# One silu for a pair's four attention gate tiles, moved into the step of the next pair's weight folds

## The chip, the cores and the metric

The kernel runs on the 8 NeuronCores of one Trainium2 chip, one batch element on each core; the cores share nothing but the chip. The time is the device time of the slowest core, in microseconds (us). Before the change it is 1130.06 us (median of three runs, 1128.65 to 1184.15).

## The reference

Each core computes two layers on x of 2048 positions by 1024 channels, and a final norm. The first layer is a gated short convolution. The second is stick-breaking attention with 16 heads of 64 channels, which the kernel takes as 8 pairs of heads:

```
h = modulated_norm(x, ...)
q, z = split(h @ w_qz, 2)            # k, v come from a second norm and w_kv
s = (q . k) / 8, for keys before the query only
a = sigmoid(s_j) * prod over later keys of (1 - sigmoid(s))
o = a @ v
o = o * silu(z)                      # the gate: silu(z) = z * sigmoid(z)
x = x + gate * (o @ w_out)
```

The change touches how `silu(z)` is computed and when; all the rest is computed as before.

## The kernel before

**Stages.** The convolution layer runs until about 370 us. Then a front stage makes k, q, v and z of pair 0, and the attention follows, from 431 us to the end at 1127 us. From step 136 on, the output projection and the final norm are mixed in.

**Units and steps.** A query tile has 512 positions, a key block 256. One (pair, query tile, key block) is a unit; a pair has 2 + 4 + 6 + 8 = 20 units, 160 in all. Pairs 0 to 5 come one after the other (unit u belongs to pair u // 20); the query tiles of pairs 6 and 7 alternate. The first two units of a query tile lie on the diagonal and are masked, the first of these has half its columns. The programs of all engines are written as one loop over steps s = -5 to 161, and in step s each engine handles several units at different stages:

- TensorE (PE): the second sum matmul of unit s (L684, here SL), a . v of unit s-1 (L696, AV), the first sum matmul of unit s+1 (L705, U), then the tasks of the step, then q . k of unit s+5 (L723, QK; L729 the mask).
- ScalarE (ACT): P of unit s (L862, an exp of the sums), L of unit s+1 (L867, a logarithm), first tasks, E of unit s+4 (L877, an exp of the scores), second and main tasks.
- VectorE (DVE): for units s+3 and s+2 the minimum (L1089) and D (L1093), first tasks, F (L1100), A of unit s (L1105, waits for P of unit s), second tasks, T (L1111), and after a query tile's last unit the product with its gate (L1117).

An engine executes its list strictly in order. SL of unit s waits for P of unit s, U of unit s+1 for L of unit s+1, QK for E of the unit before (the scores have one set of four banks), P of unit s+1 for U.

**Tasks.** A planner (class `Plan`) hangs the projections of the next pair but one into the steps. A task has parts; part 0 goes into a step's main list, later parts into the first and second lists of the following steps, one each. `k`, `q`, `v` and `z` of one tile of 512 positions have 8 (v: 32) matmuls on PE as part 0 (L617, L626) and an eviction from the one free bank as part 1: k on DVE (L973), q on ACT (L830), v on DVE (L980), z on DVE (L963). While pair n is in attention, the 16 tiles of pair n+1 are projected, one task a step, from the pair's first step on, so the last three steps of a pair have no projection.

`z` has four parts more. ScalarE's functions here are Exp and Ln, which share one function table; Silu is in another. So silu is put together from three activations with a float32 buffer `ez` (L834 Exp, L837 Ln, L840 Exp, each 128x512) and a product on DVE (L967).

`prep` of the next pair makes biases on PE (L605, L610), copies them (L950, L951) and then multiplies the pair's 8 weight blocks by per-channel factors on DVE, two instructions of 128x256 (L956) a part, in eight parts. In this kernel it stands after the eighth tile of a pair, in step 8 of its 20 steps, counted from 0.

## Time and profile before

| | us |
|---|---|
| median of the runs | 1130.06 |
| the profiled execution | 1128.94 |
| its span on the slowest core (3) | 1127.4 |
| PE busy in the span | 966.5 (86%) |
| DVE busy | 902.6 (80%) |
| ACT busy | 778.7 (69%) |
| GpSimd busy | 99.7 (9%) |

The span is the time from the first to the last instruction of one core, so 1.5 us of the profiled execution's time lie around it. The busy shares are means over stages that differ: in the convolution layer ACT is busy for less than half the time, in the attention between 526 and 921 us for 95%. Which engine sets the pace of a stretch is read from windows of it, below.

### The profile page before, as it was taken

The page shows a single profiled execution, that of the slowest core. Times are in us where ns is not written, and L with a number is a line of the kernel's source. Part 1 is how long each engine was busy: PE and PEld are TensorE (multiplying, and loading weights), DVE is VectorE, ACT ScalarE, POOL GpSimd, SP SyncE. Part 2 cuts the span into 40 slices and gives each one's busy share as a digit, 9 for nine tenths or more (in the row PEclk, how much of TensorE's full clock was granted, in tenths as well). Part 3 has the DMA queues.
Part 4 walks back from the last instruction along what each step waited for, and adds up shares of the span by engine and source line. Part 5 has one row for each costly group of instructions (what it writes and reads, how often), then busy time and mean ns, then how long its engine had stood idle before and what let it go on. Part 6 is the DMA issues. An engine that isn't in the chain of part 4 may idle for free.

```text
span 1127.4 us, 19272 instructions; the slowest of 8 cores (1119.2 to 1127.4 us)
## 1 busy us (share of the span) xinstructions
PE 966.5 (86%) x6112; PEld 410.3 (36%) x6112; DVE 902.6 (80%) x1531; ACT 778.7 (69%) x935; POOL 99.7 (9%) x111
## 2 busy tenths in 40 slices
PE   0379979899899878888998989989989999888886
PEld 0035434344344434423433433434334344332222
DVE  0653778888656555999999999999999999978786
ACT  0225424325545326999999999999999999976793
POOL 0024102111165000000000000000000000000000
PEclk9689989989999989989999999999999999998898
DMA  8979973564040012020002010020020020103114
GB/s 209 230 186 177 231 220 113 179 195 149 1 76 1 1 19 38 1 38 1 1 1 38 2 33 7 1 38 1 2 38 1 1 38 1 20 1 76 38 38 149
DMA packets 27490, 73.13 MB, mean 65 GB/s; under 512 B 2176, under 2 KB 2176, under 8 KB 27392
## 3 DMA queue, kind: packets, MB, share of 16 engines
q1 hardware_dynamic: 19904, 48.83, 14.5%
q0 software_dynamic: 7488, 23.07, 12.2%
q8 instruction: 52, 0.85, 0.3%
q14 instruction: 46, 0.38, 0.1%
HBM read 84.47 MB, written 8.39 MB: 82 GB/s over the span
## 4 chain that ended last, share of the span: by engine, by line
PE 53%; ACT 14%; DVE 13%; issue 11%; DMA 7%; SPq 1%; DVEq 0%; ACTq 0%
PE ps L655 12%; PE ps L617 9%; PE ps L562 5%; PE ps L696 5%; PE ps L705 4%; PE ps L568 4%; ACT scratch_sb L877 4%; DMA xT_sb<-modT 4%; PE ps L723 4%; ACT scratch_sb L862 4%; PE ps L684 4%; DMA xn_sb<-modT 3%; PE ps L626 3%; PE ps L729 2%; ACT scratch_sb L867 2%
## 5 line engine op out<-in xcount | busy, mean ns | idle before, releaser
L877 ACT ACTIVATE scratch_sb<-ps 128x2048 bf16<-128x2048 f32 (+1 forms) x160 | 275.2, 1720 | 37.8 <-PE ps L729 19.5
L617 PE MATMUL ps<-xn_sb,wch_sb 128*128 128x512 bf16 x768 | 185.0, 385 | 24.1 <-DVE scratch_sb L980 9.1
L1105 DVE TENSOR_TENSOR scratch_sb<-scratch_sb 128x2048 bf16<-128x2048 bf16 (+1 forms) x160 | 177.6, 1110 | 4.0 <-ACT scratch_sb L862 3.7
L655 PE MATMUL ps<-xn_sb,scratch_sb 128*128 128x512 bf16 x768 | 176.5, 380 | 0.0
L862 ACT ACTIVATE scratch_sb<-ps 128x1024 bf16<-128x1024 f32 (+1 forms) x160 | 152.3, 952 | 19.1 <-PE ps L705 18.2
L867 ACT ACTIVATE scratch_sb<-scratch_sb 128x1024 bf16<-128x1024 bf16 (+1 forms) x160 | 158.5, 991 | 0.0
L1089 DVE TENSOR_SCALAR scratch_sb<-scratch_sb 128x2048 bf16<-128x2048 bf16 (+1 forms) x160 | 101.4, 634 | 29.4 <-ACT scratch_sb L877 29.1
L617 PEld LDWEIGHTS ps<-xn_sb,wch_sb 128*128 128x128 bf16 x768 | 73.8, 99 | 119.6 <-issue 41.5
L723 PE MATMUL ps<-scratch_sb 64*128 64x512 bf16 (+1 forms) x640 | 91.6, 364 | 21.0 <-ACT scratch_sb L877 21.0
L655 PEld LDWEIGHTS ps<-xn_sb,scratch_sb 128*128 128x128 bf16 x768 | 74.8, 98 | 89.3 <-issue 2.0
L1111 DVE TENSOR_TENSOR scratch_sb<-scratch_sb 128x1024 bf16<-128x1024 bf16 (+1 forms) x160 | 100.6, 629 | 0.3
L1093 DVE TENSOR_TENSOR scratch_sb<-scratch_sb 128x1024 bf16<-128x1024 bf16 (+1 forms) x160 | 100.7, 629 | 0.1
L705 PE MATMUL ps<-scratch_sb,cst_sb 128*128 128x512 bf16 (+1 forms) x320 | 91.1, 366 | 5.9 <-ACT scratch_sb L867 5.0
L696 PE MATMUL ps<-scratch_sb 128*64 128x512 bf16 (+1 forms) x640 | 94.1, 374 | 0.0
L684 PE MATMUL ps<-scratch_sb,cst_sb 128*128 128x512 bf16 (+1 forms) x256 | 71.0, 359 | 12.9 <-ACT scratch_sb L862 12.8
L655 PE MATMUL ps<-xn_sb,wch_sb 128*128 128x512 bf16 x256 | 63.9, 403 | 16.5 <-DVE xn_sb L920 16.0
L806 ACT ACTIVATE scratch_sb<-ps,scratch_sb 128x512 f32<-128x512 f32 x32 | 22.0, 687 | 71.7 <-PE ps L655 71.6
L898 DVE SCALAR_TENSOR_TENSOR xn_sb<-xn_sb,scratch_sb 128x1024 f32<-128x1024 f32 x40 | 52.1, 1314 | 21.9 <-DMA xn_sb<-modT 21.8
L457 POOL TENSOR_TENSOR scratch_sb<-scratch_sb 128x512 f32<-128x512 f32 x32 | 46.0, 1436 | 236.1 <-ACT scratch_sb L814 236.1
L768 ACT ACTIVATE scratch_sb<-xT_sb 128x512 bf16<-128x512 f32 x64 | 35.4, 620 | 44.1 <-DVE xT_sb L936 22.1
L626 PE MATMUL ps<-wch_sb,xn_sb 128*128 128x128 bf16 x1024 | 62.8, 220 | 0.3
L626 PEld LDWEIGHTS ps<-wch_sb,xn_sb 128*128 128x128 bf16 x1024 | 59.2, 98 | 8.8 <-issue 6.1
(92 smaller groups left out, 1168.1 us busy)
## 6 DMA issues: line engine op xcount, KB each, us to landing
xn_sb<-modT SPq DMA_DIRECT2D x40, 512.0 KB, 4.6
xT_sb<-modT SPq DMA_DIRECT2D x24, 512.0 KB, 13.8
wch_sb<-wB POOLq DMA_DIRECT2D x16, 512.0 KB, 6.8
xT_sb<-xT SPq DMA_DIRECT2D x3, 2048.0 KB, 27.0
scratch_sb<-wA POOLq DMA_DIRECT2D x12, 512.0 KB, 13.0
outT<-xT_sb SPq DMA_DIRECT2D x3, 2048.0 KB, 9.8
wch_sb<-wA POOLq DMA_DIRECT2D x4, 512.0 KB, 12.2
xT_sb<-xT POOLq DMA_DIRECT2D x4, 512.0 KB, 5.8
```

The source lines that it names most:

```text
L617: m = e.matmul(bank(t), lhsT=wch[:, buf, kc, g * 128:(g + 1) * 128], rhs=xn[:, t.tt, kc, :], start=(kc == 0), stop=(kc == 7))
L626: m = e.matmul(bank(t)[:, ii * 128:(ii + 1) * 128], lhsT=xn[:, t.tt, kc, k0:k0 + 255:2], rhs=wch[:, buf, kc, 128:256], start=(kc == 0), st ...
L655: i = e.matmul(ps[:, (4 * k + gi) % 6, :], lhsT=WCH(j)[:, kc, g * 128:(g + 1) * 128], rhs=xn[:, tt, kc, :], start=(kc == 0), stop=(kc == 7))
L684: e.matmul(ps[:, 4 + hh, c0_of(u):TT], lhsT=SL, rhs=DLb[:, u % NL, hh, c0_of(u):TT], start=False, stop=True, skip_group_check=True)
L696: i = e.matmul(ps[hs, 6, c0_of(u):TT], lhsT=Vt[:, jh % 2, 2 * b + par, hs], rhs=Xb[:, u % NX, par, hh, c0_of(u):TT], start=first(u) and pa ...
L705: i = e.matmul(ps[:, 4 + hh, c0_of(u):TT], lhsT=U, rhs=DLb[:, u % NL, hh, c0_of(u):TT], start=first(u), stop=True, skip_group_check=True)
L723: i = e.matmul(ps[:, 2 * par + hh, c0_of(u):TT], lhsT=kT[hs, jh % 2, k0:k0 + 255:2], rhs=qT[hs, jh % 2, qt * TT + c0_of(u):(qt + 1) * TT], ...
L862: e.activation(out=Pb[:, u % 2, :, c0:TT], in_=ps[:, 4:6, c0:TT], func=AF.Exp, scale=-1.0).then_inc(s_P, 1)
L867: e.activation(out=DLb[:, u % NL, :, c0:TT], in_=DLb[:, u % NL, :, c0:TT], func=AF.Ln, bias=1.0, scale=1.0).then_inc(s_L, 1)
L877: e.activation(out=Xb[:, u % NX, :, :, c0:TT].rearrange("p a b c -> p (a b) c"), in_=ps[:, 0:4, c0:TT], func=AF.Exp, scale=0.125).then_inc ...
L1089: e.tensor_scalar(out=X, in0=X, scalar1=EMAX, scalar2=None, op0=ALU.min).then_inc(s_min, 1)
L1105: e.tensor_tensor(out=Xs, in0=Xs, in1=Pb[:, s % 2, None, :, c0s:TT].to_broadcast([128, 2, 2, TT - c0s]), op=ALU.mult).then_inc(s_A, 1)
```

## The change

The three activations, the product and the clamp of z at -60 go. The eviction of a z tile now writes z plus bias as float32 into room that is free at that time: for tiles 0 and 1 the place of the next pair's gate, for tiles 2 and 3 a buffer `zz`. When all four tiles of the pair are there, ScalarE runs Silu over two tiles at a time, two instructions of 128x1024 for the pair (`gates`). It does so in part 2 of the next pair's `prep`, after E of that step; in the same part VectorE folds all 16 weight pieces, which were spread over eight parts. `prep` moves behind the fourth z tile, and the order of a pair's last five tasks becomes z3, prep, k3, q3, v3. Thus it comes in step 13 of the pair, counted from 0, with part 2 in step 14 (steps 8 and 9 for pair 0, whose attention starts with five tasks done). Pair 0's own silu is a task at the end of the front stage, pair 7's four tiles take two tasks with one instruction each, in steps 124 and 133. These are nine places in all.

ScalarE's program then has 841 activations in place of 921, and 32 table loads in place of 14: at each of the nine places Silu's table is loaded, and the table of Exp and Ln again behind it.

```diff
...
@@ -44,10 +45,12 @@
     return [(no, c) for no, k0 in SQUARES.items() for c in {0: (0, 1, 2, 3), 1: (4, 5, 6, 7)}.get(k - k0, ())]
 
 
+SILUS = {0: {3: 0}, 7: {1: 0, 3: 2}}
+SILU_COUNT = lambda jh, tt: 2 * jh + tt // 2 + 1
+
 EMAX = 2.0 ** 31
 WO_STEPS, OUTS_EARLY = 3, 9
 
-ZMIN = -60.0
 BIG = 2.0 ** 30
 
 
@@ -66,7 +69,6 @@
     **{("prep", i): ["fold"] * 2 for i in range(2, 10)},
     ("k", 0): ["pj"], ("q", 0): ["pj"], ("v", 0): ["pj"], ("z", 0): ["pj"],
     ("k", 1): ["kev"], ("q", 1): ["qev"], ("v", 1): ["vev"], ("z", 1): ["zb"],
-    ("z", 2): ["ez"], ("z", 3): ["zl"], ("z", 4): ["zs"], ("z", 5): ["zg"],
     ("out", 0): ["out"], ("out", 1): ["xb"],
     ("sq", 0): ["sq"] * 3, ("sq", 1): ["sq"] * 3, ("sq", 2): ["sq"] * 2,
     ("fin", 0): ["st"] * 8, ("fin", 1): ["ln", "rst"], ("fin", 2): ["fx"] * 3, ("fin", 3): ["fx"] * 3, ("fin", 4): ["fx"] * 2,
@@ -121,7 +123,7 @@
                 need.append(("v", jh, b // 2))
                 self.chain_of[s - 1] = chain
                 if b == 0:
-                    need.append(("z", jh, qt))
+                    need.append(("silu", jh, min(t for t in SILUS[jh] if t >= qt)) if jh in SILUS else ("prep", jh + 1, 0))
             if s + 5 < n:
                 jh, qt, b = units[s + 5]
                 need += [("k", jh, b // 2), ("q", jh, qt)]
@@ -154,15 +156,21 @@
         if jh == 0:
             self.add(ready, Task("prep", 0, nsteps=10))
         order = [(kind, tt) for tt in range(NTT) for kind in "kqvz"]
-        if jh == 7:
+        if 0 < jh < 7:
+            order[12:] = [("z", 3), ("k", 3), ("q", 3), ("v", 3)]
+        elif jh == 7:
 
             order[:8] = [("k", 0), ("q", 0), ("z", 0), ("k", 1), ("q", 1), ("v", 0), ("z", 1), ("v", 1)]
         for i, (kind, tt) in enumerate(order):
             if jh == 7:
                 ready = 116 if kind != "v" else 122
-            self.add(ready, Task(kind, jh, tt, nsteps=6 if kind == "z" else 2, after=[self.task[("prep", jh, 0)]] if i == 0 else ()))
-            if i == 7 and 0 < jh < 7:
-                self.add(ready, Task("prep", jh + 1, nsteps=10))
+            self.add(ready, Task(kind, jh, tt, nsteps=2, after=[self.task[("prep", jh, 0)]] if i == 0 else ()))
+            if kind == "z" and tt in SILUS.get(jh, ()):
+                zs = [self.task[("z", jh, t)] for t in range(SILUS[jh][tt], tt + 1)]
+                self.add(ready, Task("silu", jh, tt, jo=SILUS[jh][tt], bank=False, after=zs))
+            if i == 12 and 0 < jh < 7:
+                zs = [self.task[("z", jh, t)] for t in range(NTT)]
+                self.add(ready, Task("prep", jh + 1, nsteps=3, after=zs))
         if jh + 2 < 8:
             self.add(ready, Task("load", jh + 2, bank=False))
         else:
...
@@ -189,6 +198,7 @@
         for i in range(8):
             begin[i].append(sums[i])
         begin[11].append(norm)
+        begin[22] = [silu]
         for i in range(24):
             self.advance(self.front)
             for t in begin.get(i, ()):
...
@@ -408,6 +418,15 @@
         last = lambda u: units[u][2] == 0
         masked = lambda u: units[u][2] >= 2 * units[u][1]
         gate = lambda jh, qt: zg[:, jh, tl(qt)]
+
+        def z32pair(jh, t0):
+
+            if jh == 7 or t0 == 2:
+                return zz
+            return zg[:, jh + 1, :].bitcast(F32).rearrange("p (a b) -> p a b", a=2)
+
+        z32 = lambda jh, tt: z32pair(jh, tt // 2 * 2)[:, tt % 2, :]
+        z32_free = lambda jh, tt: 2 * jh + tt // 2 if jh == 7 else 2 * jh if tt >= 2 else 0
         BG = ps[:, 7, :]
         bank = lambda t: ps[:, t.bankno, :]
 
@@ -818,6 +837,12 @@
                     squares(no, [c], sq)
             rsqrt(6, rstd[:, 0, :])
 
+            def gates(jh, t0, t1):
+                w.wait_ge(s_zb, 4 * jh + t1)
+                for tt in range(t0, t1, 2):
+                    e.activation(out=zg[:, jh, tt * TT:(tt + 2) * TT].rearrange("p (a b) -> p a b", a=2), in_=z32pair(jh, tt),
+                                 func=AF.Silu).then_inc(s_zg, 1)
+
             def part(items):
                 for t, i in items:
                     buf = t.jh % 2
@@ -829,15 +854,10 @@
                             w.wait_ge(s_qk, 20 * (t.jh - 1))
                         e.activation(out=qT[:, buf, tl(t.tt)], in_=bank(t), func=AF.Identity, bias=bias3[:, buf, 2:3],
                                      scale=1.0).then_inc(s_qev, 1)
-                    elif t.kind == "z" and i == 2:
-                        w.wait_ge(s_zb, t.at["zb"])
-                        e.activation(out=ez, in_=zb, func=AF.Exp, scale=-1.0).then_inc(s_ez, 1)
-                    elif t.kind == "z" and i == 3:
-                        w.wait_ge(s_ez, t.at["ez"])
-                        e.activation(out=ez, in_=ez, func=AF.Ln, bias=1.0, scale=1.0).then_inc(s_zl, 1)
-                    elif t.kind == "z" and i == 4:
-                        w.wait_ge(s_zl, t.at["zl"])
-                        e.activation(out=ez, in_=ez, func=AF.Exp, scale=-1.0).then_inc(s_zs, 1)
+                    elif t.kind == "silu":
+                        gates(t.jh, t.jo, t.tt + 1)
+                    elif t.kind == "prep" and i == 2 and t.jh >= 2:
+                        gates(t.jh - 1, 0, NTT)
                     elif t.kind == "sum" and i == 2:
                         squares(7, [t.jo], sq)
                     elif t.kind == "norm" and i == 0:
@@ -951,20 +971,15 @@
                         e.tensor_copy(out=vbias[:, buf, :], in_=bank(t)[:, 128:256]).then_inc(s_b3, 1)
                     elif t.kind == "prep" and i >= 2:
                         w.wait_ge(s_prep, 2 * t.jh + 2)
-                        kc = i - 2
-                        for (c0, c1, gm) in ((0, 256, GMKV), (256, 512, GMB)):
+                        for kc, (c0, c1, gm) in itertools.product(range(8) if t.jh >= 2 else (i - 2,), ((0, 256, GMKV), (256, 512, GMB))):
                             e.tensor_scalar(out=wch[:, buf, kc, c0:c1], in0=wch[:, buf, kc, c0:c1], scalar1=der[:, gm + kc:gm + kc + 1],
                                             scalar2=None, op0=ALU.mult).then_inc(s_fold, 1)
                     elif t.kind == "z" and i == 1:
                         w.wait_ge(s_pj, t.at["pj"])
                         w.wait_ge(s_b3, 2 * t.jh + 1)
-                        if t.at["zb"] > 1:
-                            w.wait_ge(s_zg, t.at["zb"] - 1)
-                        e.tensor_scalar(out=zb, in0=bank(t), scalar1=bias3[:, buf, 3:4], scalar2=ZMIN, op0=ALU.add, op1=ALU.max).then_inc(s_zb, 1)
-                    elif t.kind == "z" and i == 5:
-                        w.wait_ge(s_zb, t.at["zb"])
-                        w.wait_ge(s_zs, t.at["zs"])
-                        e.tensor_tensor(out=gate(t.jh, t.tt), in0=zb, in1=ez, op=ALU.mult).then_inc(s_zg, 1)
+                        if z32_free(t.jh, t.tt) > 0:
+                            w.wait_ge(s_zg, z32_free(t.jh, t.tt))
+                        e.tensor_scalar(out=z32(t.jh, t.tt), in0=bank(t), scalar1=bias3[:, buf, 3:4], scalar2=None, op0=ALU.add).then_inc(s_zb, 1)
                     elif t.kind == "k" and i == 1:
                         w.wait_ge(s_pj, t.at["pj"])
                         w.wait_ge(s_b3, 2 * t.jh + 1)
@@ -1113,7 +1128,7 @@
                 if 0 <= u < n and last(u):
                     jh, qt, b = units[u]
                     w.wait_ge(s_av, u + 1)
-                    w.wait_ge(s_zg, 4 * jh + qt + 1)
+                    w.wait_ge(s_zg, SILU_COUNT(jh, qt))
                     e.tensor_tensor(out=gate(jh, qt), in0=ps[:, 6, :], in1=gate(jh, qt), op=ALU.mult).then_inc(s_oz, 1)
 
             for jo in range(8):
```

Two places show it, on ScalarE and on VectorE. The names are those above; the lines of the changed kernel are shifted: P is L882, L is L887, E is L897, Silu L843; the minimum L1104, D L1108, F L1115, A L1120, T L1126, the copies of the biases L970 and L971, the folds L975, the eviction of k L988.

ScalarE before, steps 29 and 30 (pair 1 in attention), where two of the three activations of pair 2's tile z1 stand between the ones of the units:

```order
L862 ACTIVATE scratch_sb<-ps 128x1024
L867 ACTIVATE scratch_sb<-scratch_sb 128x1024
L837 ACTIVATE scratch_sb<-scratch_sb 128x512
L877 ACTIVATE scratch_sb<-ps 128x2048
L840 ACTIVATE scratch_sb<-scratch_sb 128x512
L862 ACTIVATE scratch_sb<-ps 128x1024
L867 ACTIVATE scratch_sb<-scratch_sb 128x1024
L877 ACTIVATE scratch_sb<-ps 128x2048
```

ScalarE with the change, steps 34 and 35, where the two silus of pair 2's gate stand between E of unit 38 and P of unit 35:

```order
L882 ACTIVATE scratch_sb<-ps 128x1024
L887 ACTIVATE scratch_sb<-scratch_sb 128x1024
L897 ACTIVATE scratch_sb<-ps 128x2048
L843 ACTIVATE scratch_sb<-scratch_sb 128x1024 x2
L882 ACTIVATE scratch_sb<-ps 128x1024
L887 ACTIVATE scratch_sb<-scratch_sb 128x1024
L897 ACTIVATE scratch_sb<-ps 128x2048
```

All single activations of 128x512 but q's eviction are gone, and P of unit 35 stands behind both silus (the table loads, which this list does not have, stand before the first silu and before P).

VectorE before, steps 29 to 31, from the copies of the biases to the third pair of folds:

```order
L950 COPY scratch_sb<-ps 128x4
L951 COPY scratch_sb<-ps 128x128
L1100 TENSOR_SCALAR scratch_sb<-scratch_sb 128x2x256
L1105 TENSOR_TENSOR scratch_sb<-scratch_sb 128x2048
L956 TENSOR_SCALAR wch_sb<-wch_sb,der_sb 128x256 x2
L1111 TENSOR_TENSOR scratch_sb<-scratch_sb 128x2x256
L1089 TENSOR_SCALAR scratch_sb<-scratch_sb 128x2048
L1093 TENSOR_TENSOR scratch_sb<-scratch_sb 128x2x256
L967 TENSOR_TENSOR scratch_sb<-scratch_sb 128x512
L956 TENSOR_SCALAR wch_sb<-wch_sb,der_sb 128x256 x2
L973 TENSOR_SCALAR scratch_sb<-ps,scratch_sb 128x512
```

VectorE with the change, the same place of `prep`, steps 34 and 35:

```order
L970 COPY scratch_sb<-ps 128x4
L971 COPY scratch_sb<-ps 128x128
L1115 TENSOR_SCALAR scratch_sb<-scratch_sb 128x1024
L1120 TENSOR_TENSOR scratch_sb<-scratch_sb 128x2048
L975 TENSOR_SCALAR wch_sb<-wch_sb,der_sb 128x256 x16
L1126 TENSOR_TENSOR scratch_sb<-scratch_sb 128x1024
L1104 TENSOR_SCALAR scratch_sb<-scratch_sb 128x2048
L1108 TENSOR_TENSOR scratch_sb<-scratch_sb 128x1024
L988 TENSOR_SCALAR scratch_sb<-ps,scratch_sb 128x512
L1115 TENSOR_SCALAR scratch_sb<-scratch_sb 128x1024
L1120 TENSOR_TENSOR scratch_sb<-scratch_sb 128x2048
```

The 16 folds are one block between A of unit 34 and T, and the product L967 is gone; the eviction of k3 and A of unit 35 come behind the block.

## Rows read from the trace of the kernel before

**Rows 1.** Span and mean granted TensorE clock of the slowest core.

```profile
core 3: 1127.4 us, clock 0.960
```

**Rows 2.** Windows: length, busy PE, PEld, DVE, ACT, POOL; clock, DMA, GB/s.

```profile
601.50:656.20 54.70, 51.20 (x389) 22.16 (x390) 53.50 (x102) 52.04 (x54) 0.00 (x0) 1.00 0.01 1
656.20:680.10 23.90, 20.73 (x141) 7.94 (x139) 22.88 (x37) 22.94 (x25) 1.06 (x2) 1.00 0.25 45
841.40:899.00 57.60, 54.35 (x404) 22.96 (x402) 56.63 (x106) 54.94 (x57) 0.00 (x0) 1.00 0.00 1
899.00:921.60 22.60, 22.60 (x155) 9.54 (x152) 20.97 (x37) 21.40 (x24) 2.11 (x4) 1.00 0.35 49
921.60:952.90 31.30, 30.62 (x249) 14.82 (x248) 29.88 (x53) 29.48 (x34) 0.00 (x0) 1.00 0.01 1
```

**Rows 3.** Waits, 604.2 to 682.8: waiter, releaser, us, times, longest.

```profile
PE ps L723 <- ACT scratch_sb L877: 2.6, 3, 1.3
PE ps L617 <- DVE scratch_sb L980: 1.4, 1, 1.4
PE ps L617 <- DVE scratch_sb L963: 0.9, 1, 0.9
```

**Rows 4.** Groups by line, whole span: busy us, mean ns, idle before.

```profile
L834 ACT ACTIVATE scratch_sb<-scratch_sb 128x512 f32<-128x512 f32 x32 | 20.4, 636 | 10.8 <-DVE scratch_sb L963 10.8
L967 DVE TENSOR_TENSOR scratch_sb<-scratch_sb 128x512 bf16<-128x512 f32 x32 | 21.8, 682 | 2.2 <-ACT scratch_sb L840 2.2
```

**Rows 5.** The same view for 604.2 to 682.8 us alone.

```profile
L956 DVE TENSOR_SCALAR wch_sb<-wch_sb,der_sb 128x256 bf16<-128x256 bf16 x16 | 3.8, 275 | 0.0
```

**Rows 6.** Timeline, ACT: start, length, engine, line; idle before in brackets.

```profile
657.09 1.05 ACT L867 ACTIVATE scratch_sb<-scratch_sb 128x1024 bf16<-128x1024 bf16 x1
658.04 0.62 ACT L837 ACTIVATE scratch_sb<-scratch_sb 128x512 f32<-128x512 f32 x1
658.56 1.87 ACT L877 ACTIVATE scratch_sb<-ps 128x2048 bf16<-128x2048 f32 x1
660.32 0.63 ACT L840 ACTIVATE scratch_sb<-scratch_sb 128x512 f32<-128x512 f32 x1
660.84 1.02 ACT L862 ACTIVATE scratch_sb<-ps 128x1024 bf16<-128x1024 f32 x1
```

**Rows 7.** Timeline, P on ACT and SL of its unit on PE.

```profile
656.19 1.00 ACT L862 ACTIVATE scratch_sb<-ps 128x1024 bf16<-128x1024 f32 x1
658.06 0.60 PE L684 MATMUL ps<-scratch_sb,cst_sb 128*128 128x512 bf16 x2
668.04 1.02 ACT L862 ACTIVATE scratch_sb<-ps 128x1024 bf16<-128x1024 f32 x1
670.53 0.59 PE L684 MATMUL ps<-scratch_sb,cst_sb 128*128 128x512 bf16 x2
```

**Rows 8.** Timeline of ACT around a table load.

```profile
68.58 0.69 ACT L804 ACTIVATE scratch_sb<-ps,scratch_sb 128x512 f32<-128x512 f32 x1 [31.97 <-DVE scratch_sb L1034]
69.29 1.28 ACT L806 ACT_TABLE_LOAD   x1
70.58 0.69 ACT L806 ACTIVATE scratch_sb<-ps,scratch_sb 128x512 f32<-128x512 f32 x1
71.17 0.71 ACT L808 ACTIVATE scratch_sb<-scratch_sb,vecs_sb 128x512 f32<-128x512 f32 x1
```

**Rows 9.** One line: the only Silu of 128x1024, min/median/max ns.

```profile
L782 ACT ACTIVATE scratch_sb<-scratch_sb x1: 1057/1057/1057, 6.0 to 6.0; 128x1024 f32<-128x1024 f32 x1
```

**Rows 10.** Timeline of PE on core 3 after 3.7 us without work.

```profile
1025.13 1.01 PE L568 MATMUL ps<-scratch_sb,wo_sb 128*128 128x512 bf16 x2 [3.68 <-DVE xT_sb L994]
1025.94 2.76 PE L568 MATMUL ps<-scratch_sb,wch_sb 128*128 128x512 bf16 x6
```

**Rows 11.** The same place on core 5.

```profile
1023.23 1.46 PE L568 MATMUL ps<-scratch_sb,wch_sb 128*128 128x512 bf16 x6
```

**Rows 12.** Window right after it on core 3, columns as above.

```profile
1025.10:1028.60 3.50, 3.47 (x8) 1.02 (x8) 3.16 (x5) 0.00 (x0) 0.00 (x0) 0.50 0.90 249
```

14 lines of the change are left out of this document (8 added, 6 removed).

## The prediction

> **What bounds the kernel now.** I read the clocks and spans of the cores first, then windows of one pair's attention, the waits in it, groups by line, and last the timeline of single steps. The slowest core's span is 1127.4 us [rows 1]. It stands for pairs 1 to 5, since these repeat one pattern: P of unit 40 begins at 601.5 us, that of unit 54 at 656.2, that of unit 60 at 680.1, 78.6 us for a pair. The reader is to see in the windows that no engine alone is the bound. In the first 14 steps (54.7 us) PE works 51.20, VectorE 53.50, ScalarE 52.04; in the last six, where projections run out, PE 20.73 of 23.9, VectorE 22.88, ScalarE 22.94 [rows 2]. PE's idle time is 3.5 us in the first part. Of the whole pair's, 2.6 are waits for E and 2.3 for VectorE, which evicts late because the folds stand in its way [rows 3]. So a projection's step is PE's, and the z activations and folds cost only as much as they overtop PE in their step. After 841 it is PE more clearly: 22.60 of 22.60 us and 30.62 of 31.30 [rows 2].
>
> **What goes.** Three activations a tile. They last 0.64 us [rows 4], but L837 begins 0.52 us before E does, and L840 0.52 before P [rows 6]: back to back one costs 0.52, 12 a pair 6.2. The product L967 lasts 0.68 [rows 4], about 0.6 back to back, 2.4 us of VectorE a pair. The clamp of z goes at no price, as the eviction stays. The 16 folds stay too (3.8 us of VectorE a pair [rows 5]), only in one piece.
>
> **What comes.** At each gate step two table switches and one or two silus. A switch: the activation before a load begins at 68.58, the one behind it at 70.58, 2.00 us; the next two, alike, are 0.59 apart [rows 8]; so 1.41 us. Silu over 128x1024 float32 lasts 1.06 [rows 9]; overlapped by about 0.1 like L before L837 [rows 6], 0.96. For a pair 2 x 1.41 + 2 x 0.96 = 4.74 us in one piece, against 6.2 in twelve: ScalarE saves 1.5 us a pair on balance. But the piece stands between E of unit 38 and P of unit 35, and behind P stand, on PE, SL, then AV, U, the next projection and QK. PE has one projection and one QK to do meanwhile, which normally covers E alone. What PE can swallow is the time by which P is ready before its SL: 0.87 us (P ends 657.19, SL begins 658.06), elsewhere 1.47 [rows 7]. I take 0.87, since the block follows a run of projections: **PE stands still for 3.9 us**. VectorE's folds (about 3.4 us back to back, with the copies) lie beside these 4.7 us and cost nothing; A of unit 35 waits for P anyway. Their cover is thus the silu step itself; in any other step they would cost their length over PE's slack.
>
> **The clock.** An idle time of 3.7 us on core 3 is followed by matmuls at half speed: six take 2.76 us where core 5 needs 1.46 [rows 10, 11], and the window has a granted clock of 0.50, that is 1.2 instead of 2.4 GHz [rows 12]. Core 5 had the same idle time and kept the full clock. So a standstill costs PE between 0 and some 2.2 us more (0.4 + 1.3 in those two rows, the rest in the next). I take 2.0 where PE is the bound behind it, and 1.2 where two projection steps follow and then three without any, in which ScalarE is behind and PE catches up.
>
> **The edits one by one.** SyncE's and the queues' work is unchanged; the weight loads are issued in the same steps, and `prep` five steps later finds them landed the more surely. The new wait before the silus is for an eviction of the step before and finds it done; the wait of z2's eviction for the room of `zz` is for a silu of a pair ago. The gate is used six steps or more behind its silu. All free.
>
> **The sum.**
> - Pairs 1 to 4 (four times), first 14 steps: folds and z work gone, PE's 3.5 us of idle time shrink to 1.0, not to nothing, as q's evictions and gate products stay: -2.5. Last six steps: ScalarE 22.94 - 5 x 0.52 + 4.74 = 25.1, with 0.3 of remaining waits and 1.2 for the clock 26.6 against 23.9: +2.7. Together +0.2 each: **+0.8**.
> - Pair 5, where pair 7's projections fill the last steps: -2.5 + 3.9 + 2.0 = **+3.4**.
> - Pair 0, whose block comes in step 9, like pairs 1 to 4, less its emptier end: **+0.5**.
> - Pairs 6 and 7: in step 124 two switches and one silu, 3.78 us; 3.78 - 0.87 = 2.9, and 1.0 for the clock, as a shorter standstill. In step 133, without projections, 3.78 less the three activations of z3 (1.6): 2.2. The rest of the z work gives back little where PE is 98% busy [rows 2]: -0.9. **+5.2**.
> - Front stage: the last tile's chain of three activations and product becomes 4.74 us before the first E, some 1.3 later, hidden since the next E waits for PE; VectorE's evictions come earlier: **0**.
>
> Together +9.9 us on the profiled execution's 1128.94 (span 1127.4 and 1.5 around it), 1138.8; the median shown, 1130.06, is 1.1 above that execution, so **1140 us**.
>
> Bounds of the same sum. Low: 3.1 a pair given back, 1.5 us swallowed, no fall of the clock: pairs 1 to 4 -1.6 each, pair 5 +0.1, pair 0 -1.5, pairs 6 and 7 +3: -4.8, so 1125. High: 1.5 given back, little swallowed, 2.2 for the clock everywhere: 2.2 x 4 + 5.3 + 3 + 9.7 + 1.3 = 28, so 1158. The forecast's own range is 1130 to 1150.
>
> **Rivals.**
> 1. *Faster.* ScalarE runs ahead. Without z work it waits for PE in nearly every step, enters the block with 1.5 us in hand, and the clock stays up as on core 5. For it: the 1.47 us of [rows 7], and less work in all (ScalarE 1.5, VectorE 2.4 us a pair). Against it: the step order is fixed, so nothing beyond P can be done ahead. It decides if under 3 us of standstill are left. The low sum, 1125.
> 2. *A dearer switch.* A table load might wait until ScalarE is empty. In this trace the load begins 0.02 us behind the activation before it and the next begins 0.01 behind the load [rows 8]. If emptying took another 1.28 us, as long as the load, the 16 switches in the attention would give 16 x 1.28 = 20 us more, 1160, slower by over 2%. It decides as soon as a switch between two full activations costs over 2.2 us.
> 3. *The clock falls each time and stays on the path*, also in pairs 0 to 4: 5 x 1.0 us, and 2 x 1.5 behind the two single silus: +8, so 1148.
> 4. *VectorE's block outlasts ScalarE's*, being late when it comes to the step (it is busy for 53.5 of 54.7 us today): A and then AV come 1 us late, 6 times: 1146.
>
> Beside rival 2: the Trainium skill, "ScalarE: Activation LUTs", section "What ACT_TABLE_LOAD costs", adds to a load of about 1283 ns a drain of about 1380 ns, about 2.66 us a switch. By that rule, as an estimate, the sum would be some 20 us higher; the load's length agrees with the trace (1.28 us [rows 8]), the drain does not show there.
>
> **How the numbers follow.** My forecast's mechanism 0.50 (1130 to 1150), rival 1 0.20, rival 2 0.10, rival 3 0.15, rival 4 0.05. Two per cent of 1130, 22.6 us, is about what a measurement of this kernel can tell from no change: faster is under 1107.5, slower over 1152.7. Nearly nothing of rival 1 reaches the first: 0.03. Rival 2 and a third of rival 3 lie above the second: 0.15. Within it 0.82. The range for 8 in 10 runs from 1119 to 1154: it leaves out rival 2 and the tail of rival 1.
>
> **What would show it in the changed profile.** Right: six idle times of PE of 3.5 to 4.5 us before SL, released by P, and two of about 3; a matmul line at 0.5 of the clock behind most of them; in a pair's steps 0 to 13 PE busy for over 97%; PE's waits for VectorE's evictions of z and v gone; pair period 78 to 80 us in pairs 1 to 4, 83 in pair 5. Wrong: a gap between activation and table load of over 0.1 us (rival 2), idle times under 3 us and no half clock (rival 1), or P in time while PE waits for VectorE's A or an eviction (rival 4). The forecast fails as a whole if first-part steps hardly shorten, or if they shorten by more than PE's idle time, which would mean that PE's matmuls themselves were held up.

## The result and the profile after

The changed kernel takes **1139.87 us** (median of four runs, 1139.03 to 1140.82); the kernel before, beside it on the same chip, 1129.36. The ratio is 1.0099, with a 95% interval of 1.0082 to 1.0115: about 1% slower, and surely so. Forecast were 1140 us, range 1119 to 1154, no change that passes 2%. The total was met, but with terms behind it that missed in both directions.

Some executions of the runs below are disturbed and take up to 11% longer: medians hold them, the ratios (of a run to the kernel before, timed beside it) leave them out, and small differences are read from the profiled executions, segment by segment. A segment runs from one start of P to another. Within the attention these lengths agree from core to core to a few tenths, except where the clock falls.

The slowest core, from the view of cores, which answers to [rows 1]:

```profile
core 4: 1138.6 us, clock 0.959
```

Its windows, of P of units 40 to 54 and 54 to 60 as in [rows 2], then 114 to 120, 124 to 133 and 133 to 136. Columns: start and end, length, busy time of PE, PEld, VectorE, ScalarE, GpSimd, granted clock, DMA share, GB/s.

```profile
602.80:654.70 51.90, 50.41 (x359) 21.66 (x366) 49.46 (x83) 48.63 (x47) 0.00 (x0) 1.00 0.01 1
654.70:683.80 29.10, 22.78 (x166) 9.11 (x166) 24.65 (x52) 25.50 (x24) 1.06 (x2) 0.88 0.21 37
896.40:926.50 30.10, 25.74 (x192) 11.22 (x193) 25.42 (x53) 26.47 (x26) 2.11 (x4) 0.94 0.22 36
941.40:976.40 35.00, 32.87 (x260) 15.65 (x262) 31.62 (x54) 33.65 (x33) 0.00 (x0) 1.00 0.01 2
976.40:992.20 15.80, 10.99 (x51) 3.02 (x52) 11.25 (x19) 14.15 (x14) 1.06 (x2) 0.78 0.22 34
```

Against [rows 2] the first 14 steps are 2.8 us shorter, and PE is busy for 97% of them; the last six are 5.2 us longer, 29.1 for 23.9, though ScalarE works only 2.6 us more. The granted clock is 0.88 there, where it was 1.00. This is one pair on one core: on all cores and in all four pairs these six steps take 27.6 to 29.3 us.

The waits of PE over that whole pair, in which the last three answer to [rows 3] (waiter, releaser, us, times, longest):

```profile
PE ps L703 <- ACT scratch_sb L882: 3.9, 1, 3.9
PE ps L742 <- ACT scratch_sb L897: 2.1, 3, 1.3
...
PE ps L636 <- DVE scratch_sb L988: 0.4, 1, 0.4
...
PE ps L624 <- DVE scratch_sb L982: 0.3, 1, 0.3
```

VectorE's late evictions cost 0.7 us instead of 2.3. New is the first line: SL waits for P, 3.9 us in one piece. From 500 to 1000 us on this core it is this line again; of its nine waits five are of 3.9 us and one of 3.8, the rest is small:

```profile
PE ps L703 <- ACT scratch_sb L882: 24.3, 9, 3.9
```

The place itself, on the timeline (start, length, engine, line; the idle time before it and its releaser in brackets):

```profile
656.54 1.88 ACT L897 ACTIVATE scratch_sb<-ps 128x2048 bf16<-128x2048 f32 x1
...
658.43 1.28 ACT L843 ACT_TABLE_LOAD   x1
659.12 3.21 DVE L975 TENSOR_SCALAR wch_sb<-wch_sb,der_sb 128x256 bf16<-128x256 bf16 x16
659.69 0.61 PE L742 MATMUL ps<-scratch_sb 64*128 64x512 bf16 x4
659.73 2.00 ACT L843 ACTIVATE scratch_sb<-scratch_sb 128x1024 bf16<-128x1024 f32 x2
661.75 1.28 ACT L882 ACT_TABLE_LOAD   x1
...
663.04 1.02 ACT L882 ACTIVATE scratch_sb<-ps 128x1024 bf16<-128x1024 f32 x1
...
664.21 1.01 PE L703 MATMUL ps<-scratch_sb,cst_sb 128*128 128x512 bf16 x2 [3.91 <-ACT scratch_sb L882]
...
666.97 3.47 PE L636 MATMUL ps<-xn_sb,wch_sb 128*128 128x512 bf16 x8
...
670.53 0.69 ACT L855 ACTIVATE scratch_sb<-ps,scratch_sb 128x512 bf16<-128x512 f32 x1 [1.24 <-PE ps L636]
```

ScalarE's block fills 658.43 to 663.03 without a gap, the folds end at 662.33 inside it, and PE has nothing from 660.3 to 664.2. After that PE's matmuls take nearly twice their time: SL 1.01 instead of 0.60, the projection 3.47 instead of 1.89. That projection is on the path: q's eviction L855 waits 1.24 us for it. The window of these matmuls has half the clock, 1.2 instead of 2.4 GHz:

```profile
664.20:669.50 5.30, 5.29 (x14) 1.48 (x15) 5.28 (x8) 4.55 (x4) 0.00 (x0) 0.50 0.00 0
```

The segments together, core 4 against core 4 of the kernel before:

| Segment | before | after | difference | forecast |
|---|---|---|---|---|
| pair 0 | 79.0 | 77.5 | -1.5 | +0.5 |
| pairs 1 to 4, first 14 steps | 218.8 | 207.6 | -11.2 | -10.0 |
| pairs 1 to 4, last six | 95.6 | 113.8 | +18.2 | +10.8 |
| pair 5 | 80.9 | 82.0 | +1.1 | +3.4 |
| steps 120 to 136 (pairs 6, 7) | 61.9 | 65.6 | +3.7 | +5.2 |
| the rest to the end | 146.9 | 146.4 | -0.5 | 0 |
| start of the attention | 443.8 | 445.4 | +1.6 | 0 |

The start varies from core to core between 437 and 446 us in either kernel, so its 1.6 us are no effect that could be told from chance. From it to the end, the median core takes 683.2 us before and 691.7 after: +8.5; the profiled span of the slowest core grew by 11.2.

The two parts of a pair do not hold quite the same work in both kernels. In the kernel before, `prep`'s 40 small matmuls (1.5 us of PE) and all 16 folds start within the first 14 steps; with the change the folds start behind them, and of the matmuls all but the first quarter of a microsecond. So a part of what the first 14 steps gain, the last six bear.

### The profile page after: what moved, and what is told of

Its sections match the earlier page's. It is cut to its first block, busy times and chain, and to the rows that moved or that the text cites. A ratio compares the mean times of both kernels' runs of the same rounds, so it can differ in the third digit from the quotient of the medians.

```text
span 1138.6 us, 18911 instructions; the slowest of 8 cores (1127.8 to 1138.6 us)
## 1 busy us (share of the span) xinstructions
PE 960.5 (84%) x6007; PEld 413.4 (36%) x6112; DVE 883.8 (78%) x1499; ACT 772.4 (68%) x873; POOL 100.4 (9%) x111
## 4 chain that ended last, share of the span: by engine, by line
PE 57%; ACT 12%; DVE 10%; issue 10%; DMA 7%; SPq 2%; DVEq 0%; ACTq 0%
PE ps L636 12%; PE ps L674 11%; DMA xn_sb<-modT 6%; PE ps L742 5%; PE ps L715 5%; ACT scratch_sb L897 5%; PE ps L645 5%; PE ps L724 4%; PE ps L581 4%; PE ps L587 4%; PE ps L703 3%; ACT scratch_sb L882 2%; PE ps L748 2%; SPq L548 2%; DMA xT_sb<-modT 1%
## 5 line engine op out<-in xcount | busy, mean ns | idle before, releaser
L897 ACT ACTIVATE scratch_sb<-ps 128x2048 bf16<-128x2048 f32 (+1 forms) x160 | 273.6, 1710 | 39.8 <-PE ps L748 23.9
L1120 DVE TENSOR_TENSOR scratch_sb<-scratch_sb 128x2048 bf16<-128x2048 bf16 (+1 forms) x160 | 177.7, 1110 | 9.3 <-ACT scratch_sb L882 9.3
L674 PE MATMUL ps<-xn_sb,scratch_sb 128*128 128x512 bf16 x749 | 173.8, 380 | 1.2
L882 ACT ACTIVATE scratch_sb<-ps 128x1024 bf16<-128x1024 f32 (+1 forms) x160 | 150.6, 941 | 27.9 <-PE ps L724 26.4
L887 ACT ACTIVATE scratch_sb<-scratch_sb 128x1024 bf16<-128x1024 bf16 (+1 forms) x160 | 156.3, 977 | 0.0
L1104 DVE TENSOR_SCALAR scratch_sb<-scratch_sb 128x2048 bf16<-128x2048 bf16 (+1 forms) x160 | 101.5, 634 | 45.7 <-ACT scratch_sb L897 44.6
L636 PEld LDWEIGHTS ps<-xn_sb,wch_sb 128*128 128x128 bf16 x768 | 75.9, 101 | 106.6 <-issue 30.1
L742 PE MATMUL ps<-scratch_sb 64*128 64x512 bf16 (+1 forms) x640 | 91.2, 363 | 18.2 <-ACT scratch_sb L897 18.1
L1126 DVE TENSOR_TENSOR scratch_sb<-scratch_sb 128x1024 bf16<-128x1024 bf16 (+1 forms) x160 | 100.6, 629 | 0.3
L1108 DVE TENSOR_TENSOR scratch_sb<-scratch_sb 128x1024 bf16<-128x1024 bf16 (+1 forms) x160 | 100.7, 629 | 0.1
L703 PE MATMUL ps<-scratch_sb,cst_sb 128*128 128x512 bf16 (+1 forms) x235 | 68.2, 366 | 36.0 <-ACT scratch_sb L882 32.9
L724 PE MATMUL ps<-scratch_sb,cst_sb 128*128 128x512 bf16 (+1 forms) x299 | 88.4, 373 | 6.6 <-issue 2.6
L918 DVE SCALAR_TENSOR_TENSOR xn_sb<-xn_sb,scratch_sb 128x1024 f32<-128x1024 f32 x40 | 49.8, 1258 | 22.4 <-DMA xn_sb<-modT 22.2
L918 DVE SCALAR_TENSOR_TENSOR xT_sb<-xT_sb,scratch_sb 128x1024 f32<-128x1024 f32 x24 | 29.9, 1266 | 42.0 <-DMA xT_sb<-modT 41.7
```

Of the source, the lines that this page charges most:

```text
L636: m = e.matmul(bank(t), lhsT=wch[:, buf, kc, g * 128:(g + 1) * 128], rhs=xn[:, t.tt, kc, :], start=(kc == 0), stop=(kc == 7))
L674: i = e.matmul(ps[:, (4 * k + gi) % 6, :], lhsT=WCH(j)[:, kc, g * 128:(g + 1) * 128], rhs=xn[:, tt, kc, :], start=(kc == 0), stop=(kc == 7))
L703: e.matmul(ps[:, 4 + hh, c0_of(u):TT], lhsT=SL, rhs=DLb[:, u % NL, hh, c0_of(u):TT], start=False, stop=True, skip_group_check=True)
L724: i = e.matmul(ps[:, 4 + hh, c0_of(u):TT], lhsT=U, rhs=DLb[:, u % NL, hh, c0_of(u):TT], start=first(u), stop=True, skip_group_check=True)
L742: i = e.matmul(ps[:, 2 * par + hh, c0_of(u):TT], lhsT=kT[hs, jh % 2, k0:k0 + 255:2], rhs=qT[hs, jh % 2, qt * TT + c0_of(u):(qt + 1) * TT], ...
L882: e.activation(out=Pb[:, u % 2, :, c0:TT], in_=ps[:, 4:6, c0:TT], func=AF.Exp, scale=-1.0).then_inc(s_P, 1)
```

## The experiments

All segments below are of the profiled executions; "attention" is the time from the first P to the end, median of the cores.

**1. PE kept at work beside the block.** The step's projection is issued behind QK and three times over (twice in step 124), into the same bank with the same result. In step 133 there is no projection to repeat.

```diff
-                part(plan.main[s])
+                if not block:
+                    part(plan.main[s])
...
                     i.then_inc(s_qk, 1)
+                    if block:
+                        part(plan.main[s], 3 if u // 20 < 6 else 2)
...
-                        for kc in range(8):
+                        for kc in list(range(8)) * again:
```

> The changed kernel, but in each silu step of the attention that has a projection, PE does q.k of unit s+5 first and then the step's projection three times over (twice in step 124; the same result is written again), which fills the 3.9 us in which it waits for P. It tells the price of the half clock from that of the block itself. Theory (block plus clock): the block's length stays on the path, but the clock does not fall, so the last six steps of a pair take 25.4 to 26 us in place of 27.6 to 29.3, some 3 us less in pairs 1 to 4, 2 in pair 5, 1.5 in pair 0 and 1 in pairs 6 and 7: about 1124 us. Rival (the clock is hidden behind ScalarE, which is late anyway): last six steps as before, 1140 us. Rival (extra matmuls delay the path): slower than 1140.

Measured: 1142.64 us median, lowest 1122.45, beside 1146.48 and 1124.76 of the kernel before; attention 680.6 us against 691.7 for the change. The last six steps take 26.4 us (26.5 in pair 1) in pairs 1 to 4 on every core, 27.6 to 29.3 without the filling and a little over my 26; in pair 5 they take 28.7 for 30.1 to 31.1. The first 14 stay at 51.9. Steps 120 to 136, for which I had expected 1 us, gain nothing. The window of P(54) to P(60), and PE and ScalarE in the block's step:

```profile
650.40:676.80 26.40, 23.93 (x186) 10.27 (x182) 24.55 (x52) 25.20 (x25) 1.06 (x2) 1.00 0.23 42
```

```profile
654.81 5.35 PE L636 MATMUL ps<-xn_sb,wch_sb 128*128 128x512 bf16 x24
...
658.75 1.02 ACT L886 ACTIVATE scratch_sb<-ps 128x1024 bf16<-128x1024 f32 x1
...
660.00 0.59 PE L703 MATMUL ps<-scratch_sb,cst_sb 128*128 128x512 bf16 x2
```

PE does useless work for 3.5 us, P comes no earlier, SL takes 0.59 again, the clock stays at 1.00. So the standstill's second price is the clock: 1.2 to 2.9 us a pair, 2.0 on average of core 4's four pairs (113.8 less 4 x 26.4, by four). The edit does two things, the new order and the repetition; the new order alone was not run. What is left of the block at full clock is 26.4 - 23.9 = 2.5 us.

**2. The block without its table loads.** Exp in place of Silu: the gate is then exp(z) instead of silu(z).

```diff
-                                 func=AF.Silu).then_inc(s_zg, 1)
+                                 func=AF.Exp).then_inc(s_zg, 1)
```

> The changed kernel with Exp in place of Silu in the gate steps, so the gate's function is left out and no table is loaded there; instructions and waits are otherwise the same. Theory: the block shrinks from 4.7 to 1.9 us, PE stands still for 1.1 us in place of 3.9 and keeps its clock: last six steps of a pair about 23 us, pairs 1 to 4 -5.3 each, pair 5 -5, pair 0 and pairs 6 and 7 -4 each, about 1105 us. Rival (only the loads' own length counts, no clock): 8 x 2.8 = 22 us less, 1118 us. Rival (the silus or the new order are the cost, not the loads): above 1130.

Measured: attention 670.6 us, 21 less than the change; ratio to the kernel before 0.9808 (0.9636 to 0.9979). The block's step shrinks from 8.36 to 5.52 us, so two switches cost 2.84, 1.42 each. But the last six steps take 25.5 us, not the 23 I expected, and in pair 3, where the clock fell, 27.2. The timeline of pair 2 shows what came next:

```profile
648.78 3.23 DVE L975 TENSOR_SCALAR wch_sb<-wch_sb,der_sb 128x256 bf16<-128x256 bf16 x16
...
653.72 0.75 DVE L988 TENSOR_SCALAR scratch_sb<-ps,scratch_sb 128x512 bf16<-128x512 f32 x1
...
654.62 1.89 PE L636 MATMUL ps<-xn_sb,wch_sb 128*128 128x512 bf16 x8 [1.90 <-DVE scratch_sb L988]
```

ScalarE's block now lasts 2.0 us and the folds 3.2: VectorE is late with T, min, D and then k's eviction, and PE's next projection waits 1.9 us for its bank. The folds lost their cover.

**3. The same with the folds spread again**, two in each of eight steps.

```diff
-                self.add(ready, Task("prep", jh + 1, nsteps=3, after=zs))
+                self.add(ready, Task("prep", jh + 1, nsteps=10, after=zs))
...
-                        for kc, (c0, c1, gm) in itertools.product(range(8) if t.jh >= 2 else (i - 2,), ((0, 256, GMKV), (256, 512, GMB))):
+                        for kc, (c0, c1, gm) in itertools.product((i - 2,), ((0, 256, GMKV), (256, 512, GMB))):
```

> The changed kernel with Exp in place of Silu (no table loads in the attention; the gate is then exp(z), another output than the reference's) and with the 16 folds two by two in eight steps again. In the run with Exp alone the last six steps took 25.5 us instead of the 23 to 24 I had expected, and its trace showed k3's eviction behind the folds in one piece and PE waiting 1.9 us for it. Theory A (the folds are covered by ScalarE's block only when it is longer than theirs, 4.75 against 3.23 us): with the folds spread the last six steps take 23.0 to 24.0 us. Theory B (the 1.6 us come from something else, the clock or a step's own length): 25 to 25.5 as in that run.

Measured: last six steps 23.5 us on all cores, first 14 52.3 instead of 51.9; attention 662.4 us, ratio to the kernel before 0.9821 (0.9795 to 0.9848). The folds' piece did cost 2.0 us a pair there, and spreading it gives them back. The 0.4 us in the first 14 steps stand in step 2 of pairs 2 to 5 (3.64 us for 3.26); they are not the folds themselves, which all start in steps 14 to 18, and the same spreading with Silu (experiment 4) does not have them. Their cause stays open.

**4. The changed kernel with the folds spread**, the same two lines, Silu as in the change.

> The changed kernel with the folds spread over eight parts again, two instructions each, from the silu step on (steps 34 to 38). Theory: in one piece they lie beside ScalarE's block and cost nothing; spread they come where VectorE has room in the last steps, 0.4 us a part, mostly hidden since PE and ScalarE are late there: 1139 to 1143 us. Rival (VectorE's block of 3.2 us outlasts its cover and delays A, AV and T): spreading gains 1 us a pair or more, under 1134.

Measured: last six steps 27.7 to 29.2 us, as in the change; ratio to the kernel before 1.0076 (1.0016 to 1.0136), attention 695.8 us. Beside a block of 4.6 us the folds cost nothing, spread or not. The 4 us more in the attention come from steps 124 to 133, 38.7 for 35.0: the longer preparation moves pair 7's tasks by one step, and the block of its first silu from step 124, which takes 6.84 us, to step 125, which takes 8.37. In the change PE runs no SL between the block and the next U, and a silu block of 3.7 us stood there for 1.2 us: steps 124 and 125 take 10.0 us for 8.8 before.

**5. The folds in one piece, without the silu.** The kernel before with that alone.

```diff
-                self.add(ready, Task("prep", jh + 1, nsteps=10))
+                self.add(ready, Task("prep", jh + 1, nsteps=3))
...
-                        kc = i - 2
-                        for (c0, c1, gm) in ((0, 256, GMKV), (256, 512, GMB)):
+                        for kc, (c0, c1, gm) in itertools.product(range(8) if t.jh >= 2 else (i - 2,), ((0, 256, GMKV), (256, 512, GMB))):
```

> The kernel before, with one thing changed: the 16 folds of the next pair's weights stand in one piece, in step 9 of the pair, instead of two in each of eight steps. The gate is Exp, Ln, Exp as before. Theory A (the folds are free only beside ScalarE's silu block; alone they cost their length over PE's slack, and the first 14 steps of the changed kernel are shorter because folds and activations of z are gone from the projections' steps): the piece of 3.2 us delays VectorE's A in its step, PE waits some 2 us for it, and some 1.5 us of the spread folds' delays are given back: first 14 steps 54.7 + 0.5 to 54.7 + 2, so about 55.2 to 56.7; last six 23.9 as before; whole kernel +3 to +12 us. Theory B (the 2.8 us that the changed kernel gained in these steps came from the spread folds alone): first 14 steps 52 to 53 in spite of the piece, kernel 8 to 12 us faster. Theory C (they came from the activations of z alone): 57 to 58, kernel some 15 us slower.

Measured: 1133.68 us, ratio 1.0039 (1.0022 to 1.0057), attention 687.7. First 14 steps 55.0 us where the clock held, up to 57.6 where it fell, the last six 23.9. Alone the piece costs more than it gives, but it gives much. In the kernel before both waits of PE for late evictions [rows 3] stand in step 13; on core 4, where P(53) begins at 650.05:

```profile
650.77 1.89 PE L617 MATMUL ps<-xn_sb,wch_sb 128*128 128x512 bf16 x8 [1.43 <-DVE scratch_sb L980]
...
655.55 1.89 PE L617 MATMUL ps<-xn_sb,wch_sb 128*128 128x512 bf16 x8 [0.94 <-DVE scratch_sb L963]
```

With the folds out of their way both are gone, though all of the z work is still there. Steps of pair 2 on core 4, from P to P:

| Steps of the pair | before | folds in one piece | change |
|---|---|---|---|
| 4 and 5 | 8.35 | 8.34 | 7.47 |
| 11 | 3.75 | 5.59 | 3.57 |
| 13 | 5.98 | 4.47 | 3.81 |
| the other ten | 36.6 | 36.7 | 37.1 |
| all 14 | 54.7 | 55.1 | 51.9 |

The piece takes 1.8 us in step 11 and gives 1.5 back in step 13. Of the 2.8 us that the change gains, 1.5 thus go with the folds alone, and the 0.9 of steps 4 and 5 with the z work, as the folds' new form leaves those as they were. No run has the z work gone and the folds where they were, so whether that alone would also have mended step 13 is not shown.

What the piece costs, in unit 71 (step 11 of pair 3), on core 4:

```profile
719.02 3.23 DVE L956 TENSOR_SCALAR wch_sb<-wch_sb,der_sb 128x256 bf16<-128x256 bf16 x16
...
724.03 0.76 DVE L973 TENSOR_SCALAR scratch_sb<-ps,scratch_sb 128x512 bf16<-128x512 f32 x1
...
724.93 3.12 PE L618 MATMUL ps<-xn_sb,wch_sb 128*128 128x512 bf16 x8 [1.91 <-DVE scratch_sb L973]
```

The same wait of 1.9 us as in experiment 2, and here the clock falls behind it: 3.12 for the projection instead of 1.89.

**6. The block in the last steps**, behind the last projection, where PE has little to do.

```diff
-        if 0 < jh < 7:
+        if jh == 6:
             order[12:] = [("z", 3), ("k", 3), ("q", 3), ("v", 3)]
...
-            if i == 12 and 0 < jh < 7:
+            if i == (12 if jh == 6 else 15) and 0 < jh < 7:
```

> The changed kernel with the order of a pair's tasks left as in the kernel before and prep behind the last tile, so that silu and folds come in step 17 of the pair (12 of pair 0), behind all its projections; pair 6's tasks (and so prep of pair 7) as in the change. Theory: PE has only 2.1 of 3.3 us to do in steps 17 to 19, so neither its standstill nor a half clock reaches the next pair; the block costs ScalarE's 4.7 us alone. First 14 steps 52.4 us (a projection in place of prep), last six 25.4: 77.8 in place of 80.4 a pair, 1128 us. Rival (the clock or the standstill costs as much wherever it is): 1140 us.

Measured: last six steps 28.2 to 28.8 us, first 14 at 51.9, ratio 1.0021 (0.995 to 1.0093), attention 692.6 for 691.7. I missed here. The standstill is longer, since no projection shortens it, and the clock falls on SL, AV, U, QK and the mask, which stand between one E and the next. On the timeline:

```profile
668.64 1.01 PE L703 MATMUL ps<-scratch_sb,cst_sb 128*128 128x512 bf16 x2 [4.71 <-ACT scratch_sb L882]
...
672.51 1.03 PE L748 MATMUL ps<-scratch_sb 128*128 128x256 bf16 x4
```

and the window of those groups:

```profile
668.60:674.50 5.90, 5.86 (x21) 1.23 (x22) 4.61 (x7) 4.10 (x5) 0.00 (x0) 0.50 0.01 3
```

The two steps behind the block take 4.29 and 3.71 us where they take 3.00 and 3.20 in the change. I had thought that PE would catch up in steps without projections; at half the clock it is PE that makes ScalarE wait, 1.4 us for U and 0.4 for the mask.

**7. A candidate.** The gates of pairs 0 to 5 as in experiment 1, those of pairs 6 and 7 with Exp, Ln, Exp, product, and the folds of pair 7 spread as in the kernel before.

```diff
-SILUS = {0: {3: 0}, 7: {1: 0, 3: 2}}
+SILUS = {0: {3: 0}}
...
+                    elif t.kind == "z" and i == 2:
+                        w.wait_ge(s_zb, 4 * t.jh + t.tt + 1)
+                        e.activation(out=zz[:, 1, :], in_=zz[:, 0, :], func=AF.Exp, scale=-1.0).then_inc(s_ez, 1)
...
```

> A candidate to beat both: pairs 0 to 5 as in the run with PE kept at work (one silu block a pair, PE runs the same projection three times beside it, so that its clock does not fall), pairs 6 and 7 with Exp, Ln, Exp, product and spread folds as in the kernel before. Theory A (costs lie where the steps show them, and add up): pair 0 75.6 us against 78.6 before, pairs 1 to 4 78.3 against 78.6 each, pair 5 80 against 79.6 to 81, steps 133 to 136 11.5 to 12 again against 15 to 16 in the changed kernel; attention some 4 us shorter than before: 1125 us where before has 1129, ratio 0.996 (0.993 to 0.999). Theory B (a gain in the attention is lost elsewhere, in the output stage or because the freed steps of pairs 6 and 7 wait for something else): ratio 1.000 or more.

Measured: 1137.44 us median, lowest 1120.38, beside 1145.57 and 1127.03 of the kernel before; ratio 0.9956 (0.9898 to 1.0015); attention 676.9 us against 683.2 before. Segments 75.6, 78.3 four times, 79.6, then 15.2, 35.2 and 11.5 as before: they add up as expected. The interval of the ratio holds 1, so that number alone does not show the gain.

**8. The same with the projection twice** instead of three times.

```diff
-                        part(plan.main[s], 3)
+                        part(plan.main[s], 2)
```

> The run before last's candidate (pairs 0 to 5 with one silu block a pair and PE kept at work, pairs 6 and 7 as in the kernel before), with the projection run twice beside the block instead of three times. PE's idle time ahead of SL is then some 1.9 us instead of none. Theory A (a standstill of 1.9 us costs no clock, one of 3.9 does): last six steps 26.4 us on all cores as with three, attention and output stage about 677 us as there, 1124 us as a whole, ratio 0.993 to 0.998. Theory B (the clock falls after any idle time in this place): last six 27.5 to 29 on some cores, attention 680 to 686, ratio 0.998 to 1.004.

Measured: 1140.26 us median of 13, beside 1134.52 of 17; lowest 1119.40 beside 1126.02; ratio **0.9925** (0.9871 to 0.9978), so faster than the kernel before by 0.2 to 1.3%, which in turn is faster than the change; attention 677.0 us for 683.2, last six steps 26.3 on all cores. The window of P(54) to P(60) on core 4, and one line of the waits of core 0, 500 to 900 us:

```profile
646.30:672.70 26.40, 22.06 (x177) 9.50 (x177) 24.70 (x52) 25.28 (x25) 1.06 (x2) 1.00 0.23 42
```

```profile
PE ps L707 <- ACT scratch_sb L899: 6.8, 7, 1.5
```

A standstill of 1.5 us before SL costs no clock here, one of 3.9 in the change does every time. Of the 6.2 us in the attention 3.3 are pair 0's (75.7 for 79.0), whose first nine steps take 32.5 us for 37.3 and which no longer runs at half clock around unit 14, as it did in the kernel before on every core. On core 4 there, right before and in that stretch:

```profile
496.90:500.90 4.00, 2.13 (x12) 0.54 (x12) 4.00 (x7) 4.00 (x6) 0.00 (x0) 1.00 0.79 143
500.90:504.30 3.40, 2.19 (x8) 0.48 (x10) 3.38 (x7) 3.40 (x5) 0.00 (x0) 0.50 0.70 140
```

No wait of PE before that fall is over 0.9 us, but in those 4 us it works only 2.13.

**9. The product on GpSimd.** The kernel before, with VectorE's product z * sigmoid(z) given to the idle engine.

```diff
-                    if t.kind == "load":
+                    if t.kind == "z" and i == 5:
+                        w.wait_ge(s_zb, t.at["zb"])
+                        w.wait_ge(s_zs, t.at["zs"])
+                        e.tensor_tensor(out=gate(t.jh, t.tt), in0=zb, in1=ez, op=ALU.mult).then_inc(s_zg, 1)
+                    elif t.kind == "load":
```

> The kernel before, with one thing changed: the gate's product z * sigmoid(z) of each tile runs on GpSimd, which stands idle in the attention, instead of VectorE. GpSimd's products over 128x512 take 1.44 us in the trace of the kernel before, VectorE's took 0.68 (0.6 back to back). It tells how much of the 2.8 us that the changed kernel gains in a pair's first 14 steps comes from VectorE's 2.4 us a pair alone. Theory A (VectorE's late evictions make PE wait, so work taken from VectorE shows): first 14 steps 54.7 less 0.8 to 1.8, so 53 to 54; last six 23.9 or 0.3 less; kernel 5 to 10 us faster. Theory B (only ScalarE's activations count): 54.7 as before. Theory C (GpSimd at work makes VectorE's own instructions longer): slower than before.

Measured: 1141.58 us beside 1139.17, ratio 1.0065 (1.003 to 1.0099), attention 687.6. First 14 steps 55.2 us, 56.5 where the clock fell once more. The timeline of core 3:

```profile
602.37 1.59 POOL L481 TENSOR_TENSOR scratch_sb<-scratch_sb 128x512 bf16<-128x512 f32 x1 [5.64 <-ACT scratch_sb L844]
...
602.75 1.36 DVE L1100 TENSOR_SCALAR scratch_sb<-scratch_sb 128x512 bf16<-128x512 bf16 x1
```

VectorE's F over 128x512, 0.28 us elsewhere, ends 0.15 us behind GpSimd's product and lasts 1.36. From 601.5 to 656.2 us on this core VectorE is busy for 53.69 us, in the kernel before for 53.50: the 2.4 us a pair of the product did not become idle time, as delays like this one stand in their place. How much of the change's 2.8 us is VectorE's and how much ScalarE's share this run therefore cannot tell. The Trainium skill, "SBUF — State Buffer", section "SBUF: two separate sides", says that GpSimd and VectorE, the latter in some of its modes, share one pair of ports, and whichever starts first has it for the whole instruction; by that rule F would wait for GpSimd's product to end, and the trace agrees: 603.96 and 604.11.

**10. Ln and the second Exp on GpSimd too**, as a sum, a power of -1 and the product.

```diff
+                        e.tensor_scalar(out=ez, in0=ez, scalar1=1.0, scalar2=None, op0=ALU.add).then_inc(s_zl, 1)
...
+                        e.tensor_tensor(out=ez, in0=ez, in1=mone.to_broadcast([128, TT]), op=ALU.pow).then_inc(s_zs, 1)
```

> The kernel before, with the gate's Ln and second Exp taken from ScalarE as well: GpSimd computes 1 + exp(-z), its power -1 and the product with z, three instructions a tile of 1.44 us or more; ScalarE keeps one Exp, and no table is loaded. A candidate to beat both kernels. Theory A (what both engines are relieved of shows as in the run with Exp in place of Silu and spread folds, 52.3 and 23.5 us against 54.7 and 23.9): first 14 steps 51.9 to 53, last six 23.2 to 23.9, no clock loss, kernel 10 to 20 us faster, ratio 0.982 to 0.991. Theory B (GpSimd's power takes far longer than 1.44 us, or GpSimd at work slows VectorE, so that z's next eviction and PE behind it wait): ratio 1.00 or more, with PE idle before z's or the next projection.

Measured: 3304.4 us beside 1139.17. The group of the power, on the slowest core:

```profile
L486 POOL TENSOR_TENSOR scratch_sb<-scratch_sb 128x512 f32<-128x512 f32 x32 | 2634.4, 82326 | 4.8
```

82.3 us for one power over 128x512: 32 of them are 2634 of the 3304 us, more than the whole increase.

## Why the prediction was right, and where it was not

**What bounds the kernel.** That PE bounds the first 14 steps, and that z work and folds cost only through the evictions before which PE waits: forecast -2.5, measured -2.8, with PE busy for 97% of them and its waits for evictions in the whole pair down from 2.3 to 0.7 us. The cause was rightly named: experiment 5 takes the folds alone out of the way, and both waits go. Within the 2.8 us PE's idle time went from 3.5 to 1.5, not to 1.0; the other 0.8 are busy time of PE (51.20 to 50.41), in a window that `prep`'s matmuls have left. In steps 4 and 5, where 0.9 us are gained, PE has no wait over 0.3 us in either kernel, so by what way the z work cost them is not shown.

**The block.** Its parts were right: a switch 1.41 forecast, 1.42 measured; ScalarE's work in the last six steps at full clock 25.1 forecast, 25.20 measured; SL's wait for P 3.9 forecast, 3.91 measured; folds inside the block for nothing, which experiments 2 to 5 show from both sides.

**Last six steps, +2.7 forecast, +4.5 measured** (18.2 by four): the term that failed. Two sizes in it were wrong. The "remaining waits", taken at 0.3 us, are 1.2: at full clock, in experiment 1, the six steps last 26.4 with 25.2 of ScalarE's work. The prediction's own [rows 2] had 23.9 with 22.94, so 1.0 of idle time, and it put less than that behind the change without a reason. ScalarE's waits that the trace lists there come to 0.9, one wait for PE's mask; the same six steps of the kernel before had one of 0.8 too. I had added the block to ScalarE's busy time as though it could be packed densely. Added to the step it comes out: ScalarE's own three activations take 3.62 us, as in the step behind the block in experiment 1, and with the forecast's 4.74 that is the 8.36 measured. And the clock, taken at 1.2 us because PE would catch up in three steps without projections, costs 2.0 on average. Together 1.7 of the 1.8 that were missing.

**Pair 0**, +0.5 forecast, -1.5 measured (-0.8 to -2.0 by core): its first nine steps, for which I had assumed a pair's usual gain, are 4.8 us shorter; the eleven with the block are 2.8 to 4.0 longer. These eleven had a stretch at half clock in the kernel before too. **Pair 5**, +3.4: on cores whose first part was 54.7 us before, 51.9 + 30.1 to 31.1 against 54.7 + 24.9, +2.4 to +3.4; on core 4 the kernel before already had a slower clock there once (56.0), so only +1.1. **Pairs 6 and 7**, +5.2, measured +3.7: step 133 cost 3.6 to 4.2 (2.2 forecast), with a clock of 0.78 behind it, but steps 124 and 125 are only 1.2 us longer (3.9 forecast). I had made its standstill from the slack before SL, and at this place no SL follows; PE's U waits 1.71 us for L instead. With the z work's relief around it, steps 120 to 133 together take 49.9 us for 50.4.

```profile
950.01 0.38 PE L724 MATMUL ps<-scratch_sb,cst_sb 128*128 128x256 bf16 x2 [1.71 <-ACT scratch_sb L887]
```

**The total** was met by luck: one term sized 7.4 us too small stands beside four that were together 7.0 us too dear. The rivals: no gap before a table load in the attention is over 0.02 us (rival 2 falls), the folds end before the block (rival 4 falls), ScalarE does not run ahead (rival 1 falls). Rival 3, the clock on the path each time, was nearer to what happens than the forecast's own mechanism: it does fall at every full block, and its price of 2.2 us a pair (1.2 and 1.0) is near the 2.0 measured. It forecast 1148 only because it stood on the forecast's other terms.

The Trainium skill, "ScalarE: Activation LUTs", section "What ACT_TABLE_LOAD costs", gives about 2.66 us for a switch with its drain. The load's 1.28 us agree with the trace; experiment 2 measures 1.42 for the whole, and the measurement decides.
